# Decoder block on 8 cores: order of the key squares, a resident output weight, and copies given to ScalarE

### What is the reference?

```
h = rmsnorm(x)                                   # x: (2, 8192, 1024)
u, q, k, v, gl = split(h @ w_in)
ya = causal_multiscale_pool(u, pool_w, pool_scale) @ w_branch_a
q, k = rmsnorm(q per 64), rmsnorm(k per 64)      # QK norm
yb = differential_attention(q, k, v, lam, ...) @ w_branch_b
g  = sigmoid(gl + gate_b)
x  = x + (g[0] * ya + g[1] * yb) @ w_out
x  = x + relu(rmsnorm(x) @ w_ff1)**2 @ w_ff2
```

### Which lines change?

It has four parts. In the projection the square of a K head or of Q is emitted ahead of the sum of the one before, a sum follows its square by one product and not two, the row scaling of a block is emitted one piece later (from group 2 on), and every other transpose goes to bank 4. The output weight is loaded once into the memory of dead K and V groups after attention and used from there for the last two slots; the ring no longer carries it for them. In the last two slots ScalarE copies one of the three value banks of a head, the transposed head result, u and the pooled product, which VectorE copied. The second feed-forward weight's first quarter is loaded in the feed-forward stage, not in the tail, and its loads are spread over seven pieces.

```diff
 def sched_AB(Apieces, NA, NB_, a_at, b_at):
     for i, a in enumerate(Apieces):
         a()
+        n_sc = len(scales)
         for k in range(len(NB_)):
             if b_at[k] == i:
                 NB_[k]()
+        for _ in range(n_sc):
+            scales.pop(0)()
         for k in range(len(NA)):
             if a_at[k] == i:
                 NA[k]()
...
-                    P.emit("dve", I("tensor_scalar", out=hbs[k], in0=xs[x_], scalar1=lnv, ...))
+                    def scale():
+                        P.emit("dve", I("tensor_scalar", out=hbs[k], in0=xs[x_], scalar1=lnv, ...))
+                    if late[0]:
+                        scales.append(scale)
+                    else:
+                        scale()
...
-                    norm_B(hbs[st["k"]], t_hb[st["k"]], dst, t_dst, 7)
+                    tcount[0] += 1
+                    norm_B(hbs[st["k"]], t_hb[st["k"]], dst, t_dst, 4 if late[0] and tcount[0] % 4 in (1, 3) else 7)
...
 def v_piece(r):
-        flush_pend(1 if r == 0 else 0)
         ...
+        flush_pend(0)                 # after the copy of V
 def k_piece(h):                       # and q_piece
         ...
-        flush_pend(1)
         norm_tail(bi, 37, KTg[g][:, h, :], t_KT[g], bank)
+        flush_pend(1)
...
+            late[0] = g > 1
+            if g > 1:
+                tcount[0] = 0
...
-            seq += [("wu", 0, s), ("wo", 0, s), ("wo", 1, s)] if s > 0 else [("wo", 0, s), ("wo", 1, s)]
+            seq += [("wu", 0, s), ("wo", 0, s), ("wo", 1, s)] if s > 1 else [("wu", 0, s)] if s > 0 else []
+        woR = [view(R[0] + 8192 * n, [4096], BF16) for n in range(2)]
+        def load_wo():
+            for n in range(2):
+                P.emit("sync", I("dma_start", out=woR[n], in_=wob[n * 128:(n + 1) * 128, :]), ..., stream=f"lwo{n}")
...
-                if inattn[0]:                                   # copy of u, and of the pooled product
+                if inattn[0] and tile_no[0] < ends[7]:          # else ScalarE
...
 def fin1(idx):
     for b_, lo, n in ((4, 0, 387), (5, 387, 387), (6, 774, 258)):
+        if idx >= 8 and b_ == 5:
+            P.emit("act", I("activation", out=Oflat[:, lo:lo + n], in_=bank(b_)[:, 0:n], func=AF.Copy), ...)
+        else:
             P.emit("dve", I("tensor_copy", out=Oflat[:, lo:lo + n], in_=bank(b_)[:, 0:n]), ...)
...
 def fin3(idx, s, h):
+    if idx >= 8:
+        P.emit("act", I("activation", out=onT[:, s % 2, h * 512:(h + 1) * 512], in_=b7[:, 0:512], func=AF.Copy), ...)
+    else:
         P.emit("dve", I("tensor_copy", out=onT[:, s % 2, h * 512:(h + 1) * 512], in_=b7[:, 0:512]), ...)
...
-        for i in range(4):
-            sched.setdefault(6 + 5 * i, []).append(lambda i=i: load_w(1, 0, i))
+        sched[5] = [load_wo]
...
-                    for q in (1, 2, 3):
-                        for j in range(4):
-                            load_w(1, q, j)
+                    ws = [(q, j) for q in range(4) for j in range(4)]
+                    for i, c in enumerate((3, 3, 3, 2, 2, 2, 1)):
+                        A[i] = both(A[i], some(c))              # c loads of the second weight
```

More of the change, by code:

```diff
@@ L241, in build_nc @@
                                      "pcab", "pco", "pcp", "pc1", "pc2", "fst0", "fst1", "fwr0", "fwr1", "lxr2", "lxr3", "lsm", "lwu", "lht", "rg0", "rg1", "rg2",
-                                     "lxr0", "lxr1", "lxr4", "lxr5", "lht0", "ldn0", "ldn1", "ldn2", "ldn3", "sx0", "sx1", "sx2", "sx3", "sx4", "sx5", "ldo0", "ldo1",
+                                     "lxr0", "lxr1", "lxr4", "lxr5", "lht0", "lwo0", "lwo1", "ldn0", "ldn1", "ldn2", "ldn3", "sx0", "sx1", "sx2", "sx3", "sx4", "sx5", "ldo0", "ldo1",
                                      "so0", "so1", "ld_g2", "ld_g1", "ld_sg"] + [f"lf{i}" for i in range(8)]
@@ L364, in sched_AB @@
                         NA[k]()
+        late = [False]
+        scales = []
+        tcount = [0]
         def norm_pieces(srcs):
@@ L384, in pa @@
                                           None, None)
-                    P.emit("dve", I("tensor_scalar", out=hbs[k], in0=xs[x_], scalar1=lnv, scalar2=None, op0=ALU.mult),
-                           reads=[t_xs[x_], t_l], writes=[t_hb[k]])
+                    def scale():
+                        P.emit("dve", I("tensor_scalar", out=hbs[k], in0=xs[x_], scalar1=lnv, scalar2=None, op0=ALU.mult),
+                               reads=[t_xs[x_], t_l], writes=[t_hb[k]])
+                    if late[0]:
+                        scales.append(scale)
+                    else:
+                        scale()
                 def pb(dst=dst, t_dst=t_dst, st=st):
-                    norm_B(hbs[st["k"]], t_hb[st["k"]], dst, t_dst, 7)
+                    tcount[0] += 1
+                    norm_B(hbs[st["k"]], t_hb[st["k"]], dst, t_dst, 4 if late[0] and tcount[0] % 4 in (1, 3) else 7)
                 pa_ld.append(ld)
@@ L465, in piece @@
                                reads=[t_wm[1][kc]] + th, writes=[tb[bi]])
+                    norm_tail(bi, 37, KTg[g][:, h, :], t_KT[g], bank)
                     flush_pend(1)
-                    norm_tail(bi, 37, KTg[g][:, h, :], t_KT[g], bank)
                 return piece
@@ L476, in q_piece @@
                                reads=[t_wm[2][kc], th[0]], writes=[tb[bi]])
+                norm_tail(bi, 36, QT[g // 4][:, :, (g % 4) * 128:(g % 4 + 1) * 128], t_Q[g // 4], None)
                 flush_pend(1)
-                norm_tail(bi, 36, QT[g // 4][:, :, (g % 4) * 128:(g % 4 + 1) * 128], t_Q[g // 4], None)
             def cast_piece(fn, last):
@@ L626, in build_nc @@
             else:
-                A[1] = both(A[1], lambda: flush_pend(1), zero_qz)
+                A[1] = both(A[1], zero_qz)
                 A[2] = both(A[2], lambda: make_qz(0, 3, 0))
@@ L659, in build_nc @@
         t_t = M.tok(o_t, 2048, "t"); t_o = M.tok(o_o, 2048, "o"); t_on = M.tok(o_on, 1024, "on")
-        t_Oev = M.tok(o_Oev, 4160, "Oev")
+        t_Oev, t_Oev2 = M.toks(o_Oev, 4160, 2, "Oev")
         t_rz = Tok("rz"); t_ssq = Tok("ssq"); t_rs = Tok("rs")
@@ L755, in build_nc @@
             seq += [("fo", n, s) for n in range(8)]
-            seq += [("wu", 0, s), ("wo", 0, s), ("wo", 1, s)] if s > 0 else [("wo", 0, s), ("wo", 1, s)]
+            seq += [("wu", 0, s), ("wo", 0, s), ("wo", 1, s)] if s > 1 else [("wu", 0, s)] if s > 0 else []
+        woR = [view(R[0] + 8192 * n, [4096], BF16) for n in range(2)]
+        def load_wo():
+            assert not inattn[0]
+            for n in range(2):
+                T[f"wo{n}"] = M.tok(R[0] + 8192 * n, 8192, f"wo{n}")
+                P.emit("sync", I("dma_start", out=woR[n], in_=wob[n * 128:(n + 1) * 128, :]), reads=[t_pco], writes=[T[f"wo{n}"]], stream=f"lwo{n}")
         def ring_next(k):
@@ L859, in fin @@
                 t = lazy("mixed", o_mixed, 4096)
-                if inattn[0]:
+                if inattn[0] and tile_no[0] < ends[7]:
                     P.emit("dve", I("tensor_scalar", out=mixed[:, g, :], in0=bank(st["b"]), scalar1=small[:, 24 + g:25 + g], scalar2=None,
@@ L950, in f @@
                         st["b"] = pick()
-                    k = slot_of[("wo", hf, s)]
+                    if s > 1:
+                        k = slot_of[("wo", hf, s)]
+                        wv_, tw = ring[k], T[f"ring{k}"]
+                    else:
+                        wv_, tw = woR[hf], T[f"wo{hf}"]
                     P.emit("pe", I("matmul", bank(st["b"]), lhsT=merged[:, kc, blk * 128:(blk + 1) * 128],
-                                   rhs=ring[k][:, kc * 512:(kc + 1) * 512], start=(kc == 0), stop=(kc == 7)),
-                           reads=[T[f"ring{k}"], T["merged"]], writes=[tb[st["b"]]])
+                                   rhs=wv_[:, kc * 512:(kc + 1) * 512], start=(kc == 0), stop=(kc == 7)),
+                           reads=[tw, T["merged"]], writes=[tb[st["b"]]])
                 return f
@@ L966, in fin @@
                        reads=[T[f"xr{k}"]], writes=[t_x1d[s][blk]], stream=f"sx{k}")
-                if blk == 3:
+                if blk == 3 and s > 1:
                     ring_next(slot_of[("wo", hf, s)])
@@ L1105, in fin1 @@
             for b_, lo, n in ((4, 0, 387), (5, 387, 387), (6, 774, 258)):
-                P.emit("dve", I("tensor_copy", out=Oflat[:, lo:lo + n], in_=bank(b_)[:, 0:n]),
-                       reads=[tb[b_]], writes=[t_Oev])
+                if idx >= 8 and b_ == 5:
+                    P.emit("act", I("activation", out=Oflat[:, lo:lo + n], in_=bank(b_)[:, 0:n], func=AF.Copy),
+                           reads=[tb[b_]], writes=[t_Oev2])
+                else:
+                    P.emit("dve", I("tensor_copy", out=Oflat[:, lo:lo + n], in_=bank(b_)[:, 0:n]),
+                           reads=[tb[b_]], writes=[t_Oev])
         def head_end(idx, s, h):
@@ L1117, in q1 @@
             def q1():
-                P.emit("dve", I("reciprocal", out=rz, in_=Oev[:, :, :, 128]), reads=[t_Oev], writes=[t_rz])
```

(24 more changed lines are left out.)

### What did one profiled run look like?

How to read it: one execution, slowest core, us unless ns; L and a number is a source line. 1 busy time by engine, 2 the same in 40 slices (tenths; PEclk the granted TensorE clock), 3 DMA queues, 4 the chain that set the end, 5 groups by cost and what they waited for, 6 DMA issues and landing times.

```text
span 1671.9 us, 33098 instructions; the slowest of 8 cores (1656.5 to 1671.9 us)
## 1 busy us (share of the span) xinstructions
PE 1556.6 (93%) x12112; PEld 955.1 (57%) x12112; DVE 639.9 (38%) x1160; ACT 983.4 (59%) x1399; POOL 65.2 (4%) x109
## 2 busy tenths in 40 slices
PE   5898888899999999999999998888999999999999
PEld 2444444458778887777777776533444444444444
DVE  4565555542430421322333347644543151250320
ACT  6776666669998999888888877521232040130220
POOL 0000000000000000000100001101000000000000
PEclk9999999999999999999999999999999999999999
DMA  9456666317654322335462144465570211201101
GB/s 291 122 139 132 136 137 132 109 58 190 143 115 91 75 61 58 83 95 132 98 158 77 58 140 158 133 222 193 174 255 21 79 54 39 87 26 62 40 16 73
DMA packets 61086, 186.47 MB, mean 112 GB/s; under 512 B 22576, under 2 KB 23216, under 8 KB 56752
## 3 DMA queue, kind: packets, MB, share of 16 engines
q1 hardware_dynamic: 56096, 154.86, 29.8%
q0 software_dynamic: 4832, 29.50, 10.1%
HBM read 179.22 MB, written 47.32 MB: 135 GB/s over the span
## 4 chain that ended last, share of the span: by engine, by line
PE 65%; ACT 17%; issue 6%; DMA 5%; DVE 5%; SPq 1%; ACTq 0%; DVEq 0%; POOL 0%; POOLq 0%
PE psum L173 65%; ACT arena L173 17%; DVE arena L173 5%; DMA arena<-wch 2%; DMA arena<-x1s 1%; DMA arena<-w_qkv 1%; SPq L173 1%; DMA x1s<-arena 1%; ACTq L163 0%; DMA arena<-xkv 0%; DMA arena<-wob 0%; DMA arena<-cst 0%; DVEq L163 0%; POOL arena L173 0%; ACT L173 0%
## 5 line engine op out<-in xcount | busy, mean ns | idle before, releaser
L173 PE MATMUL psum<-arena 128*128 128x129 bf16 (+3 forms) x12112 | 1556.6, 287 | 111.5 <-DVE arena L173 54.0
L173 PEld LDWEIGHTS psum<-arena 128*128 128x128 bf16 x12112 | 955.1, 98 | 712.4 <-issue 185.5
L173 ACT ACTIVATE arena<-psum,arena 128x1024 bf16<-128x1024 f32 (+4 forms) x709 | 638.2, 955 | 169.0 <-PE psum L173 159.3
L173 ACT ACTIVATE arena<-psum 128x512 bf16<-128x512 f32 (+1 forms) x292 | 171.5, 593 | 398.0 <-PE psum L173 370.8
L173 DVE SCALAR_TENSOR_TENSOR arena<-psum,arena 128x512 bf16<-128x512 f32 (+1 forms) x240 | 169.0, 710 | 255.2 <-ACT arena L173 203.3
L173 ACT ACTIVATE arena<-arena 128x1 f32<-128x1 f32 (+3 forms) x314 | 172.4, 562 | 61.9 <-PE psum L173 16.5
L173 DVE COPY arena<-psum 128x1024 bf16<-128x1024 bf16 (+5 forms) x162 | 97.3, 602 | 237.3 <-PE psum L173 235.6
L173 DVE TENSOR_TENSOR arena<-arena 128x512 bf16<-128x512 f32 (+7 forms) x213 | 143.8, 687 | 85.3 <-ACT arena L173 42.1
L173 DVE SCALAR_TENSOR_TENSOR arena<-arena,psum 128x512 f32<-128x512 f32 x64 | 43.5, 687 | 140.6 <-PE psum L173 138.4
L173 DVE TENSOR_TENSOR arena<-psum,arena 128x512 f32<-128x512 f32 x32 | 22.1, 691 | 196.0 <-PE psum L173 196.0
L173 DVE TENSOR_SCALAR arena<-arena 128x1024 bf16<-128x1024 f32 (+3 forms) x123 | 61.5, 502 | 62.7 <-ACT arena L173 57.9
(11 more groups left out here) (9 smaller groups left out, 10.6 us busy)
## 6 DMA issues: line engine op xcount, KB each, us to landing
arena<-xkv SPq DMA_DIRECT2D x64, 512.0 KB, 4.8
arena<-wch SPq DMA_DIRECT2D x32, 768.0 KB, 5.8
w_b<-w POOLq DMA_DIRECT2D x32, 512.0 KB, 5.7
arena<-w_b SPq DMA_DIRECT2D x32, 512.0 KB, 9.2
arena<-x1s SPq DMA_DIRECT2D x32, 512.0 KB, 4.2
arena<-w_gc SPq DMA_DIRECT2D x8, 1024.0 KB, 12.7
arena<-xkv SPq DMA_DIRECT2D x32, 256.0 KB, 7.1
arena<-wob SPq DMA_DIRECT2D x8, 1024.0 KB, 6.2
```

Source lines behind the costliest of these rows:

```text
L173: return lambda e: getattr(e, name)(*a, **k)
```

### How long did it take before?

| | before |
|---|---|
| median of 3 runs | 1677.2 us (1673.27 to 1677.36) |
| profiled execution: time | 1673.49 us |
| profiled execution: span of the slowest core | 1671.9 us |
| TensorE busy | 1556.6 us, 93% |
| ScalarE busy | 983.4 us, 59% |
| VectorE busy | 639.9 us, 38% |
| TensorE busy, 0 to 100 us | 73.5 us |
| TensorE busy, 100 to 270 us (projection) | 153.2 us of 170 |
| TensorE busy, 400 to 1000 us (attention) | 574.3 us of 600 |
| TensorE busy, 1100 to 1200 us (tail) | 87.5 us of 100 |

### What happened to the run time?

Faster: a run takes 1.6% less time than it did.

The changed kernel takes 1649.7 us (median of four runs, 1647.63 to 1751.72) against 1676.0 us for the kernel before on the same chip: a ratio of 0.9841, 95% interval 0.9817 to 0.9865, 26 us less. The execution in which one die was held at a lower clock (1751.72 us) is left out of this ratio (without it the median is 1648.0 us), and such executions are left out of all times and ratios that follow. The profiled execution took 1647.95 us, with a span of 1646.4 us on its slowest core.

A forecast was written before the change was run, and what follows sets the result against it. The prediction took TensorE, busy 93% of the span, to bound the kernel, so only its waits could pay: 22 (projection) + 7 - 1 (tail) = 28 us, from 1677.2 to 1649 us, range 1639 to 1662 us.

The forecast's parts named there:

- the steady group of the projection: Projection, one row group of 21.35 us: four TensorE waits, 2.2 us in all, shrink to 0.5 us.
- multiplying it by 13 groups: Projection: 1.7 us saved per row group, times 13 groups, makes 22 us.
- the late fourth load: Projection: later scaling frees the row buffer about a microsecond later, making the last normalization tight; 0.5 us waiting left per group.
- the tail at 7 us less 1: Tail: resident output weight removes nearly all of two weight waits (2.92 and 5.20 us), 7 us; 1 us off for one-go load.
- The cost feared from loading 2 MB of output weight in one go: Tail: the one-go load runs while the ring of weight buffers is also fed; 1 us taken off.
- that move: Second feed-forward weight: its loads move into a stage with little traffic and cost nothing.
- the copies are worth nothing net: Last two slots: TensorE waits 2.9 us for VectorE, 6.8 for ScalarE; moving copies between them gains nothing net.
- The way to a slower end: Late fourth load makes TensorE wait 2.6 us per group, one-go load costs ring 8 us net: about 1684 us; slower 0.03.

### Why the total was right, and its terms were not

The forecast was 1649 us, and 1649.7 us was measured, a ratio of 0.9841 (0.9817 to 0.9865). Three terms made it up: 22 us from the projection, 6 from the tail, nothing net from the copies of the last two slots. Measured by stage they are 14.1, 14.5 (11.7 in the tail and 2.8 in the feed-forward) and a loss of 2.1. The errors cancelled, so that the total came out within a microsecond is luck; that the waits of the steady group and the long waits of the tail shrank, as forecast, is not.

**The main cause.** TensorE does the same work with less waiting, in two stages. In the projection each sum of a key head now follows its square by one product, and no two sums run back to back through their one PSUM bank. That reordering alone, put into the kernel before, ended the projection 17.7 us sooner (366.5 to 348.8 us) and gave 1655.3 us against 1673.4. In the tail the output weight no longer takes two of the three weight buffers, and 2 MB of feed-forward weight are loaded later. These two alone gave 1659.5 us, a ratio of 0.9898: waits for weights of 12.1 us on one core fell to nothing that the profile lists, and TensorE's granted clock in the tail rose from 0.96 to 1.00.

**Right: the steady group of the projection.** Four waits of 0.47, 0.90, 0.48 and 0.35 us, each with a cause of its own, were to shrink from 2.2 to 0.5 us. The group went from 21.35 to 19.64 us, with one wait of 0.64 us left: the first transposes wait for the scaling that is now emitted later (in one group it ends at 100.61 us, and they begin at 100.87). The reordering by itself removed the first two waits and left the other two, at 0.53 and 0.34 us, with a group of 19.93 us.

**Wrong: multiplying it by 13 groups.** That step took all groups as alike, 22 us in sum, and 14.1 were measured. From the fifth group on, twelve plain groups, the projection did take 20.5 us less (248.4 to 227.9, medians of six cores), 1.7 us each. But the third and fourth group have a fifth row block, the halo rows, and took 48.0 us together where they had taken 44.0. There the late scaling stands on VectorE behind a key head's scaling that waits 2.04 us for ScalarE, and the block's transposes share bank 4 with the sum emitted just before them. TensorE waits 2.05 us in one of them and 2.04 in the other. With only this block scaled at once and transposed through bank 7, the two groups took 42.6 us and the projection ended at 346.3 us instead of 352.4, 20.2 us sooner than before and near the 22 predicted. With only the scaling put back it ended at 348.8. On cores of the same granted clock the two groups took 47.8 us with the change, 45.9 with the scaling put back and 42.7 with both: 1.9 us are the late scaling and 3.2 the bank. So the late scaling and the second bank, worth 0.3 us in a plain group (19.93 to 19.64), cost more in two groups than they won in the others: the whole projection part gains 14.1 us where its reordering alone gains 17.7. The remaining loss lies ahead of the third group, which begins 2.7 us later than before; 1.9 of it comes with the reordering alone, and its cause stays open.

**Not shown to cost: the late fourth load.** The deferred scaling was to make the last row norm of a group tight. ScalarE does wait 8.9 us in 160 us for row blocks, where before it had no such wait, but in the steady group TensorE has only the 0.64 us wait for the first transposes.

**Wrong: the tail at 7 us less 1.** The step took two waits, 2.92 us for an output weight and 5.20 us for the next gate weight, and left out the other gate waits of the same stage (0.87, 2.73 and 0.38 us) and the clock. After the 5.20 us wait TensorE's granted clock was 0.50, that is 1.2 GHz; over the whole tail it was 0.96, and 578 matmuls took 123.1 us. With the tail part alone, the clock was 1.00, 2.4 GHz, and the same 578 took 119.8 us: 3.3 us that no wait shows. The Trainium skill, "TensorE: Matmul & The Clock Gate", Part 1, "What's actually happening", says that the array runs at 1.2 GHz when it has been idle and at 2.4 GHz when it has been busy; the trace agrees, 0.50 behind the wait and 1.00 where the waits are gone. The cost feared from loading 2 MB of output weight in one go did not show: with the tail part alone the profile of that core lists no wait of TensorE for a weight in the tail; with the whole change one of 1.43 us is left.

The ring's places are not the whole of it. With only the 2 MB of feed-forward weight moved out of the tail, and the output weight still in the ring, the kernel gained 0.4% (ratio 0.9960): the two long waits stayed at 3.10 and 4.57 us, the earlier gate waits shrank, and the feed-forward was already 2.8 us shorter. So the moved loads made the small waits and the buffers the long ones. The prediction had put that move at nothing; alone it was worth 6.7 us. The feed-forward's part of it is a wait of TensorE for VectorE, up to 3.4 us before and none with the loads moved, and a granted clock of 0.99 in the first block of three cores, which rose to 1.00; a core that had neither took no longer before than after. Whether the loads acted through their traffic or through their place in the issuing queue was not tried.

**Wrong: the copies are worth nothing net.** The waits for VectorE and for ScalarE in these slots (2.9 and 6.8 us) were weighed against each other, without asking where a copy would stand in ScalarE's order. Those two figures also cover only 860 to 1040 us, that is most of the third slot and half of the fourth; over both slots of that core they were 6.9 and 8.9 us. ScalarE runs two score tiles ahead of the PV products, so a bank copy at a head's end comes after two exponentials (2.12 us) of the next head. It ran at 874.17 us, 1.3 us after the head's last copy on VectorE began; before, it had begun 2.7 us ahead of that copy. The next head's PV products waited 0.62 us for it. The Trainium skill, "TensorE: Matmul & The Clock Gate", the specification table at its head, gives ScalarE a strict first-in, first-out queue; the rows agree, since the copy runs only behind the two exponentials. The third slot grew from 152.8 to 157.0 us. The fourth shrank from 71.5 to 69.4, but not by its waits, which were 10.4 us on one core before and 10.6 after: the granted clock stayed at 1.00 in it on four of six cores, where before it had stayed there on one. At the same clock of 1.00 it took 70.3 us before and 69.4 after. With all these copies back on VectorE the slots took 152.5 and 71.7 us and the kernel 1646.1 us (ratio 0.9819, 0.9800 to 0.9838). The slots differ by more than their noise; the two ratios to the kernel before overlap. Which of the four copies costs what in the third slot was not tried, nor why the clock fell on fewer cores in the fourth.

**The way to a slower end did not come.** It asked for 2.6 us of waiting per group through the fourth load; 0.64 was measured in the plain groups. In the two groups with a fifth block TensorE did wait 2 us at a time, but for the late scaling and the bank, not for a load. The time given for that end does not follow from its own terms either: 0.4 us more in each of 13 groups and 8 us net in the ring make about 1690 us, not 1684.

### What carries over to other kernels?

Before multiplying a saving by a count of iterations, look for the iterations that carry extra work: here two of sixteen lost 4 us where each plain one won 1.7. When a copy is moved to another engine, ask what that engine has been given ahead of it, not only how busy it is: an engine that runs ahead of the consumer puts the copy behind its own lead. And in a stage with waits of several microseconds, count all of them and the granted clock behind them, not only the longest.

### What did the runs show of the hardware that was not expected?

- The granted clock fell to 0.50 (1.2 GHz) behind a 5.2 us wait in the tail before. In the tail as a whole that was 123.1 us of TensorE for 578 matmuls, against 119.8 us at a clock of 1.00 with the tail part alone: 3.3 us beside the 11.7 us of idle time that went (17.9 to 6.2).
- The granted clock fell also where no wait was long. In the fourth slot before, on core 1, TensorE was busy 3.6 of 7.5 us (1051.0 to 1058.5 us), the longest wait being 1.3 us, and from 1059 to 1062 us the clock was 0.50. Over the slot that is 60.9 us of TensorE at 0.98 for the 575 matmuls that took 58.5 at 1.00 after.
- A wait in the profile can name an engine that had been done before: the 2.05 us wait of the fifth block's transposes is put down to ScalarE, but VectorE's scaling of that block ended at 91.84 us, just before they began, and putting that scaling earlier shortened the wait to 1.32 us.
